# New column order, zero padding and norm order in an encoder step on eight cores; halo fix on Pool, other weight rows split

**Profiler page.** One profiled execution on the slowest core, in us unless ns is written; L12 is line 12 of the kernel. 1 busy time (PEld: TensorE's weight loads), 2 busy tenths in 40 slices (PEclk: granted clock), 3 DMA queues, 4 the chain that ended last, 5 costly groups with the idle time before them and its releaser, 6 DMA issues.

```text
span 289.6 us, 6664 instructions; the slowest of 8 cores (288.0 to 289.6 us)
## 1 busy us (share of the span) xinstructions
PE 278.5 (96%) x2432; PEld 257.7 (89%) x2432; DVE 242.8 (84%) x529; ACT 200.7 (69%) x380; POOL 50.3 (17%) x84
## 2 busy tenths in 40 slices
PE   7899999999999999999999989999999999999992
PEld 3899888998989888888999979999999999999991
DVE  5696397899798879875798984979999998999984
ACT  4896437677358888775949220989989878697910
POOL 0120250024076322000300001101000001114240
PEclk9599999999999999999999999999999999999998
DMA  6999999999956599329689996899999999899402
GB/s 118 328 312 338 289 317 307 306 307 283 328 209 220 218 269 313 148 96 266 231 234 317 273 298 240 223 262 297 320 335 328 317 321 326 213 319 310 162 0 79
DMA packets 23315, 75.15 MB, mean 259 GB/s; under 512 B 3597, under 2 KB 4269, under 8 KB 23284
## 3 DMA queue, kind: packets, MB, share of 16 engines
q1 hardware_dynamic: 22852, 73.75, 80.9%
q0 software_dynamic: 288, 0.70, 0.6%
q10 hardware_dynamic: 144, 0.29, 0.3%
HBM read 73.46 MB, written 1.27 MB: 258 GB/s over the span
## 4 chain that ended last, share of the span: by engine, by line
PE 55%; DVE 27%; ACT 7%; issue 6%; DMA 2%; DVEq 0%; SPq 0%; ACTq 0%
DVE w_lo L849 13%; PE ps L1279 10%; PE ps L1336 8%; PE ps L1263 8%; PE ps L1308 6%; PE ps L1289 5%; PE ps L1348 4%; PE ps L1232 3%; PE ps L1237 3%; ACT w_hi L606 3%; DVE cv L1056 2%; DMA w<-wkv 2%; PE ps L1402 2%; PE ps L1443 2%; PE ps L1425 1%
## 5 line engine op out<-in xcount | busy, mean ns | idle before, releaser
L606 ACT ACTIVATE w_hi<-w 128x1024 fp32r<-128x1024 f32 (+2 forms) x114 | 113.2, 1004 | 11.3 <-PE ps L1263 3.5
L849 DVE TENSOR_TENSOR w_lo<-w,w_hi 128x1024 bf16<-128x1024 f32 (+1 forms) x98 | 116.6, 1208 | 2.2 <-ACT w_hi L606 1.0
L1279 PE MATMUL ps<-hl,w_hi 128*128 128x280 f32 (+1 forms) x592 | 92.5, 301 | 1.4 <-DVEq L901 0.8
L1279 PEld LDWEIGHTS ps<-hl,w_hi 128*128 128x128 f32 x592 | 79.5, 188 | 5.4 <-issue 5.1
L1289 PE MATMUL ps<-b,w_lo 128*128 128x140 bf16 (+1 forms) x592 | 47.8, 225 | 0.0
L1289 PEld LDWEIGHTS ps<-b,w_lo 128*128 128x128 bf16 x592 | 36.4, 98 | 4.1
L616 ACT ACTIVATE tmp<-ps 128x140 f32<-128x140 f32 (+1 forms) x68 | 19.0, 281 | 20.3 <-PE ps L1289 19.6
L1336 PE MATMUL ps<-ghl,w_hi 128*128 128x280 f32 x176 | 25.6, 297 | 0.0
L1308 PE MATMUL ps<-a_op,w 128*128 128x142 f32 (+1 forms) x192 | 24.8, 286 | 0.1
L1308 PEld LDWEIGHTS ps<-a_op,w 128*128 128x128 f32 x192 | 23.7, 189 | 0.4 <-issue 0.4
L1336 PEld LDWEIGHTS ps<-ghl,w_hi 128*128 128x128 f32 x176 | 23.2, 189 | 0.0
(11 more groups left out here) (169 smaller groups left out, 407.0 us busy)
## 6 DMA issues: line engine op xcount, KB each, us to landing
w<-wall SPq DMA_DIRECT2D x124, 512.0 KB, 9.8
w<-wall SPq DMA_DIRECT2D x8, 384.0 KB, 9.3
w<-wkv SPq DMA_DIRECT2D x8, 256.0 KB, 8.1
x<-xt SPq DMA_DIRECT2D x3, 384.0 KB, 8.9
w<-ws SPq DMA_DIRECT2D x1, 512.0 KB, 16.9
x<-xfirst SPq DMA_DIRECT2D x2, 192.0 KB, 4.2
tab<-tabs SPq DMA_DIRECT2D x1, 384.0 KB, 12.3
y<-s_pa SPq DMA_DIRECT2D x1, 280.0 KB, 2.1
```

What stands on the lines that cost most here:

```text
L606: act.activation(high_part(n), raw(n), ACT.Copy).then_inc(w_hi_done, 1)
L849: dve.tensor_tensor(low_part(n), raw(n), high_part(n).bitcast(F32), ALU.subtract).then_inc(w_lo_done, 1)
L1279: pe.matmul(both_halves(n), high_part(slot)[:, P * k:P * k + P], hl[:, k], start=k == 0, stop=k == KT - 1, skip_group_check=True)
```

**Old kernel.**

| what | value |
|---|---|
| time, median of 3 | 291.06 us |
| the profiled execution's own time | 291.41 us |
| its span, core 1 (the slowest) | 289.6 us |
| span and mean granted clock, core 0 | 288.0 us, 0.998 |
| span and mean granted clock, core 1 | 289.6 us, 0.984 |
| PE / DVE / ACT / POOL busy, share of the span | 96% / 84% / 69% / 17% |
| chain that ended last | PE 55%, DVE 27%, ACT 7% |
| granted clock of core 1, 8 to 14 us from the start | 0.50 |

**Computes.**

```python
h = rms_norm(x, ln_mix_g)
u, vg, q, k, v, gates = split(h @ w_in)
A = gelu(u) * (w_s_masked @ layer_norm(gelu(vg)) + b_s)        # chunks of 128
B = window attention over 128, 16 query heads, 4 key heads, with sinks and distance penalty
x = x + (sigmoid(gA) * (A @ w_pa) + sigmoid(gB) * (B @ w_pb)) @ w_o
a, val = split(rms_norm(x, ln_ffn_g) @ w_up)
a_ext = concatenate([hist, a])                                  # two rows of history
c = b_conv + sum(w_conv[i] * a_ext[i:i + S] for i in range(3))
x = x + (gelu(c) * val) @ w_down
y = rms_norm(x, ln_final_g)
```

**Patch.** The columns become halo, share, halo, first chunk, second chunk: 140 wide everywhere, 138 in the down projection. A gate row is copied from PSUM as two overlapping pieces of 76 (152 columns), so the convolution works on 2 x 74. Pool applies `follows` and the history in two operations; DVE applied them in one. In the `o` stage the gain `ffn_g` goes from DVE to ACT, the residual becomes one operation, and the weight splits of three units on ACT and on DVE are issued inside the norm. Units `a` 3 and `val` 3, 4, 8, 12, 20 become split, `val` 10 becomes whole. At the start five zero products replace three, and two more follow once the first weights have landed.

```diff
-            "a": m < 4 or m > 20, "val": m % 4 == 0 or m < 4 or m > 20}.get(kind, False)
+            "a": m < 3 or m > 20, "val": m in (10, 16) or m < 3 or m > 20}.get(kind, False)
-IDLE = (7, 3, 2)
+IDLE = (7, 5, 2)
+HIGHS_IN_NORM = (UNIT["val", 0], UNIT["a", 1], UNIT["val", 1])
+LOWS_IN_NORM = (UNIT["a", 1], UNIT["val", 1], UNIT["a", 2])
...
-            return {"a": NF, "val": NF, "d": NG}.get(UNITS[n][0], NA)
+            return NG if UNITS[n][0] == "d" else NA
...
+            def look_back(f):
+                pool.wait_ge(*out_of(UNIT["a", f]))
+                looked_at = row_parts(f)[:, :, 0:HALO]
+                before = column("hist", 4 * f, 4).rearrange("p (c t) -> p c t", c=2)
+                pool.tensor_scalar(looked_at, looked_at, column("follows"), 1.0, ALU.mult, ALU.mult).then_inc(halo_kept, 1)
+                pool.wait_ge(halo_kept, f + 1)
+                pool.tensor_tensor(looked_at, looked_at, before, ALU.add).then_inc(row_step, 1)
...
-                pool.wait_ge(row_step, f + 1)
...
+            def scaled(m):
+                act.wait_ge(x1_ready, m + 1)
+                act.activation(xn[:, m, :], x1[:, m, :], ACT.Copy, scale=column("ffn_g", m)).then_inc(source["x1g"], 1)
...
                 if kind == "o" and m:
                     squares(m - 1, x1[:, m - 1, :], x1_ready, sq2_ready, acc2_step)
+                    scaled(m - 1)
...
                     squares(KT - 1, x1[:, KT - 1, :], x1_ready, sq2_ready, acc2_step)
+                    scaled(KT - 1)
+                    for i in HIGHS_IN_NORM:
+                        highs_ahead(i)
...
-                for to, a, b in WITH_GAP:
-                    last = dve.tensor_tensor(x1[:, m, to:to + b - a], first[:, a:b], other[:, a:b], ALU.add)
-                last.then_inc(x1_ready, 1)
+                dve.tensor_tensor(x1[:, m, :], first[:, 0:NA], other, ALU.add).then_inc(x1_ready, 1)
...
-                a = a_row[:, f % 2]
+                a = row_parts(f)
...
-                    dve.tensor_tensor(a[:, 0:NF], bank(n)[:, 0:NF], rstd2[:], ALU.mult).then_inc(evacuated[BANK_OF[n]], 1)
+                    dve.tensor_tensor(a, two_parts(bank(n)), two_parts(rstd2[:]), ALU.mult).then_inc(evacuated[BANK_OF[n]], 1)
...
-                dve.wait_ge(*out_of(n))
-                looked_at = a[:, F_HB:F_HB + 2 * (F_HS - F_HB)].rearrange("p (c t) -> p c t", c=2)[:, :, 0:HALO]
-                before = column("hist", 4 * f, 4).rearrange("p (c t) -> p c t", c=2)
-                dve.scalar_tensor_tensor(looked_at, looked_at, column("follows"), before, ALU.mult, ALU.add).then_inc(row_step, 1)
...
-                    dve.tensor_scalar(xn[:, m, :], x1[:, m, :], column("ffn_g", m), None, ALU.mult).then_inc(source["x1g"], 1)
                 if (kind, m) == ("a", 0):
-                    add_squares(KT - 1, sq2_ready, acc2_step, NF)
+                    add_squares(KT - 1, sq2_ready, acc2_step, NA)
+                    lows_ahead(LOWS_IN_NORM[0])
+                    lows_ahead(LOWS_IN_NORM[1])
                     mean_squares(1, mcol2)
-                    factor_rows(1, rstd2[:], rstd2_ready, 1)
+                    lows_ahead(LOWS_IN_NORM[2])
+                    factor_rows(1, ((rstd2[:, 0:NA], 0),), rstd2_ready)
...
                 idle_products(IDLE[1], UNUSED_BANK)
+                pe.wait_ge(w_in[0], 16)
+                idle_products(IDLE[2], UNUSED_BANK)
                 pe.wait_ge(row_by_act, 2)
```

More of the change, by code:

```diff
@@ L49 @@
 TOK = 384
-A_AT = HALO
+HA_AT = HALO + SHARE
+A_AT = HA_AT + HALO
 B_AT = A_AT + CHUNK
-HS_AT = B_AT + CHUNK
-S_AT = HS_AT + HALO
-NA = S_AT + SHARE
+NA = B_AT + CHUNK
+NG = NA - HALO
 XA_AT = H2C + CHUNK - HALO
[L57 to L65, removed]
+XTOK = A_AT
+CONV_STEP = B_AT - HALO
+CONV_IN = 2 * B_AT
+CONV_OUT = 2 * CONV_STEP
+NT = CONV_STEP + B_AT
 XQ = 16
@@ L263, in program @@
         bias = put(late, "bias", [P, DEEP, 2 * P])
-        a_op = put(late, "a_op", [P, KT, NF])
+        a_op = put(late, "a_op", [P, KT, NA])
         q = put(late, "q", [P, KT, P])
-        o = x1 = put(late, "o_x1", [P, KT, NF])
-        hl1 = put(late, "hl1", [P, KT * 2 * NA], F32R)
+        o = x1 = put(late, "o_x1", [P, KT, NA])
+        hl1 = put(late, "hl1", [P, KT, 2 * NA], F32R)
         s = pa = put(late, "s_pa", [P, KT, NA])
@@ L272, in program @@
         sc = put(late, "sc", [P, SC_DEEP, 2 * HALF])
-        a_row = put(rest, "a_row", [P, 2, F_HB - HALO + 2 * (NF - F_HB)])
+        a_row = put(rest, "a_row", [P, 2, CONV_IN])
         vv = put(rest, "vv", [P, ROWS_DEEP, NG])
-        cv = put(rest, "cv", [P, ROWS_DEEP, NG])
+        cv = put(rest, "cv", [P, ROWS_DEEP, CONV_OUT])
         gsrc = put(rest, "gsrc", [P, ROWS_DEEP, NG])
@@ L301, in program @@
         xa = sb("xa", [P, KT, NA])
-        xn = sb("xn", [P, KT, NF])
-        hl0 = sb("hl0", [P, KT * 2 * NF], F32R)
-        b0 = sb("b0", [P, KT, NF], BF16)
+        xn = sb("xn", [P, KT, NA])
+        hl0 = sb("hl0", [P, KT, 2 * NA], F32R)
+        b0 = sb("b0", [P, KT, NA], BF16)
         u = merged = x2 = sb("u_merged_x2", [P, KT, NA])
-        sq = sb("sq", [P, SQ, NF])
+        sq = sb("sq", [P, SQ, NA])
         acc = sb("acc", [P, TOK])
@@ L324, in program @@
         st = sb("st", [P, SC_DEEP, 3, 2])
-        tmp = sb("tmp", [P, 3, NF])
+        tmp = sb("tmp", [P, 3, NT])
         mb = sb("mb", [P, 2, NA])
-        rstd2 = sb("rstd2", [P, NF])
+        rstd2 = sb("rstd2", [P, NT])
+        rstd_a = sb("rstd_a", [P, NA])
         av = sb("av", [P, 2, NG])
@@ L334, in program, with two_parts, row_parts, conv_parts @@
         bs = row[:, ROW_BS:].rearrange("p (g t) -> p g t", g=GROUPS)
-        def views(width, src, hl, b):
-            return src[:, :, 0:width], hl[:, 0:KT * 2 * width].rearrange("p (k t) -> p k t", k=KT), b[:, :, 0:width]
+        OPERANDS = {"xn": (xn, hl0, b0), "a": (a_op, hl1, b1), "o": (o, hl0, b0), "merged": (merged, hl1, b1),
+                    "x1g": (xn, None, None), "x1n": (a_op, hl0, b0)}
         def halves_of(hl):
-            return hl.rearrange("p k (h t) -> p k h t", h=2)
-        OPERANDS = {"xn": views(NA, xn, hl0, b0), "a": views(NA, a_op, hl1, b1), "o": views(NA, o, hl0, b0),
-                    "merged": views(NA, merged, hl1, b1), "x1g": (xn[:], None, None), "x1n": views(NF, a_op, hl0, b0)}
+            return hl[:].rearrange("p k (h t) -> p k h t", h=2)
+        def two_parts(row):
+            return bass.AP(tensor=row.tensor, offset=row.offset, ap=[list(row.ap[0]), [CONV_STEP, 2], [1, B_AT]])
+        def row_parts(f):
+            return a_row[:, f % 2].rearrange("p (c t) -> p c t", c=2)
+        def conv_parts(f):
+            return cv[:, f % ROWS_DEEP].rearrange("p (c t) -> p c t", c=2)
         LATER = {"u": u, "gb": gate_b, "ga": gate_a, "pa": pa}
@@ L560, in _ @@
                 pool.wait_ge(x_in[X_PIECE[k]], 16)
-                pool.tensor_copy(xa[:, k, :], x[:, k, XA_AT:XA_AT + NA]).then_inc(xa_kept, 1)
-            pool.wait_ge(zeroed, 5)
+                pool.tensor_copy(xa[:, k, HA_AT:NA], x[:, k, XA_AT:SC])
+                pool.tensor_copy(xa[:, k, 0:HA_AT], x[:, k, SC:SC + HA_AT]).then_inc(xa_kept, 1)
+            pool.wait_ge(zeroed, 7)
             factor(0, rcol, mcol)
@@ L590, in _ @@
                 if kind == "a":
+                    look_back(m)
                     keep_tail(m)
@@ L622, in whole_out @@
                 if kind == "q":
-                    act.activation(q[:, m], bank(n)[:, A_AT:HS_AT], ACT.Copy)
-                    act.activation(qx[:, m, 0:HALO], bank(n)[:, 0:HALO], ACT.Copy)
-                    last = act.activation(qx[:, m, HALO:XTOK], bank(n)[:, HS_AT:NA], ACT.Copy)
+                    act.activation(q[:, m], bank(n)[:, A_AT:NA], ACT.Copy)
+                    last = act.activation(qx[:, m, 0:XTOK], bank(n)[:, 0:XTOK], ACT.Copy)
                 else:
@@ L713, in begin_convolution @@
                     act.wait_ge(g_ready, f - ROWS_DEEP + 1)
-                act.activation(cv[:, f % ROWS_DEEP], a_row[:, f % 2, 0:NG], ACT.Identity, bias=column("conv_b", f), scale=column("conv_w", f))\
+                act.activation(conv_parts(f), row_parts(f)[:, :, 0:CONV_STEP], ACT.Identity, bias=column("conv_b", f), scale=column("conv_w", f))\
                     .then_inc(conv_begun, 1)
             def gelu_gates(f):
-                pair = cv[:, f % ROWS_DEEP:f % ROWS_DEEP + 2, :]
+                pair = cv[:, f % ROWS_DEEP:f % ROWS_DEEP + 2, 0:NG]
                 act.wait_ge(conv_step, 2 * f + 4)
@@ L740, in squares, with highs_ahead @@
                 act.activation(sq[:, k % SQ, 0:src.shape[-1]], src, ACT.Square).then_inc(done, 1)
+            def scaled(m):
+                act.wait_ge(x1_ready, m + 1)
+                act.activation(xn[:, m, :], x1[:, m, :], ACT.Copy, scale=column("ffn_g", m)).then_inc(source["x1g"], 1)
+            def highs_ahead(n):
+                for c in slots_ahead(n, AHEAD_HI):
+                    weight_high(c)
             for n in range(EARLY, len(UNITS)):
```

(89 more changed lines are left out.)

27 lines of the change are left out of this document (13 added, 14 removed).

**Estimate beforehand.** PE was taken to bound the kernel where the change acts, with DVE as full in the feed-forward. Savings of 4.5 us less 1.2 us taken back for DVE gave 291.06 - 4.5 + 1.2 = 287.8 us, range 285.8 to 290.2.

**After the run.** The kernel now needs 1.5% more time.

| what | before | after |
|---|---|---|
| time, median | 291.16 us (4 runs, 291.01 to 291.36) | 295.75 us (4 runs, 295.26 to 313.51) |
| ratio | 1 | 1.0151, 95% interval 1.0133 to 1.0169 |
| profiled execution: time, slowest span | 291.41 us, 289.6 us | 295.79 us, 294.0 us |
| PE / DVE / ACT / POOL busy | 96 / 84 / 69 / 17% | 95 / 84 / 71 / 25% |

The kernel is 1.5% slower, where 1.1% faster had been forecast. In one run after (313.51 us) and in many later ones some cores had a lower granted clock; ratios use the undisturbed runs alone (after: three, median 295.71 us), and where a kernel has none, spans and stretches of its undisturbed cores are given and said to be such.

What follows compares the result with a forecast made beforehand.

Steps and rivals of the forecast that it cites:

- The halo operation leaves with 4.8 us: On DVE: dropping the halo operation frees 4.8 us, leaving 3 us more DVE work, for which 1.2 us was taken back.
- 2.4 us of it in the norm's idle time: In the norm: about 2.4 of DVE's 3 us more work falls in idle time, the rest where DVE is full.
- Five more split units save 1.2 us: On PE: a split unit costs 1.82 us against 2.05 whole, so five more net save 1.2 us.
- Two columns fewer save 1.3 us: Gate, value and down units on PE: two columns of 142 (140 in down) are 1.4%, estimated at 1.3 us.
- The o stage gives 1.3 us: In the o stage: DVE loses eight gains and eight residual halves, so PE regains 1.3 of its 1.65 us idle.
- More zero products bring slow cores over, 0.7 us: At the start: more zero products bring some cores running at a low clock over to the faster start, 0.7 us.
- ACT should get the row no later than now: In the gate rows: Pool's two operations start right after the row is out, so ACT gets it no later.
- The way to a slower kernel that had been named as the strongest: Feed-forward: 7 us of rests and rows unpaid, Pool makes ACT 0.3 us late over 22 rows; about 293 us; slower 0.09.

**Why the prediction was wrong.**

**The cause of the loss.** A split unit's weights are divided by ACT and DVE, and DVE's part, the weight rest, takes 1.2 us. The change splits five units more (net: `a` 3 and value rows 3, 4, 8, 12, 20 split, 10 whole), and DVE, which was already full in the gate and value rows, pays for it. With the table of whole units put back and everything else of the change kept, a core took 289.3 us where a core with the same start took 294.0 in the changed kernel. Of these 4.7 us, 4.2 lie between the first mean-square product and the last down product; the rest lies at the end, where cores differ by as much. The slowest core's whole span had grown by 4.4 us. The loss came in two places. From the norm's factor to the first down product the kernel took 72.7 us, 69.9 with the table put back and 70.3 before. Between the mean squares and the factor it took 4.1 us, 2.6 with the table put back and 2.3 before. That it is DVE's part of the splits was shown for the first of the two by shortening four weight rests alone, 3.2 us of DVE work with PE's and ACT's work unchanged: that stretch fell from 72.7 to 70.4 us.

**"The halo operation leaves with 4.8 us": the step that failed.** The sum took the 22 halo operations at their busy time and let them pay for most of the splits, so that DVE had 3 us more work, priced at 1.2 us. The operation stood between two convolution taps of which the second waits for the first. Taps with it took 0.75 us before, without it 0.77 in the changed kernel, and 0.79 when it was put back, which lengthened neither the stretch to the first down product (72.5 us, 72.7 without) nor the time. It freed next to nothing. DVE's extra work was therefore the whole 7 to 8 us of weight rests, rows and wider pieces, not 3.

**"2.4 us of it in the norm's idle time."** The idle time was there but not at the place where the rests were put. Two stand ahead of the read of the mean squares and made it 1.4 us late (+1.96 us against +0.54 from the products' start). The third ran beside Pool's power, which took 1.64 us and not 0.72; where only that happened, the stretch was 2.6 us and not 2.4. PE stood 1.46 us. Taking the rests out of the norm was worse still, 298.5 us: the split unit `a` 3 then held PE 3.0 us behind them.

**"Five more split units save 1.2 us."** The size was right per unit (1.81 against 2.05 us of PE) and worth nothing, since PE waited for value rows instead, 3.6 us against 0.2.

**"Two columns fewer save 1.3 us."** Between the norm's factor and the first down product 0.4 us came (70.3 to 69.9 us with the old table), with 0.7 us of waits for value rows against 0.2. In the down products 0.3 to 0.4 us came only with the halo on DVE (33.0 us against 33.3 to 33.4 before); with Pool's halo they took 33.5.

**"The o stage gives 1.3 us."** Right in kind, 1.0 us: from the first mean-square product to the last took 145.9 us and not 146.9, the same in every variant. PE's idle time from 160 us to the last mean-square products fell from 1.65 to 0.90 us and did not vanish.

**"More zero products bring slow cores over, 0.7 us."** Wrong in sign for the slowest core. With the old number of them the changed kernel took 294.71 us, not 295.71; the intervals overlap at their ends, so the size is rough. The forecast had looked at one kind of slow core. Before, three cores idled 0.8 to 1.6 us just ahead of the first real product and had a granted clock of 0.50 to 0.62 from 8 to 12 us; in the changed kernel no core has that, and with the old number put back two cores had it again (0.50 to 0.67). The three cores whose products are fast from about 6 us on now reach the first mean-square product at 25.4 to 26.1 us, where before such cores took 26.9 to 28.5. On the other five cores the granted clock is 1.00, before and after, and yet products take twice as long up to about 13 us. There seven zero products take 3.17 us where three took 1.46, and the first mean-square product starts at 28.7 to 29.1 us, where it had started at 26.7 to 28.0. These cores set the time. Products at the start of core 3 after (late), of core 7 with the old number (late), and of core 6 after (early):

```profile
7.56 3.17 PE L1240 MATMUL ps<-zeros 128*128 128x512 bf16 x7
10.17 1.20 PE L1264 MATMUL ps<-xg_hi,w_hi 128*128 128x384 f32 x2
```

```profile
7.57 1.46 PE L1240 MATMUL ps<-zeros 128*128 128x512 bf16 x3
8.47 1.20 PE L1262 MATMUL ps<-xg_hi,w_hi 128*128 128x384 f32 x2
```

```profile
6.08 1.68 PE L1240 MATMUL ps<-zeros 128*128 128x512 bf16 x7
7.92 0.59 PE L1264 MATMUL ps<-xg_hi,w_hi 128*128 128x384 f32 x2 [0.17 <-DVE row L952]
```

**"ACT should get the row no later than now."** It got it later, 0.79 us behind the row against 0.43. With the halo put back on DVE the kernel took 294.79 us and not 295.71; 0.2 us of that came between the norm's factor and the first down product and 0.5 us in the down products. The two intervals overlap (1.0101 to 1.0144 and 1.0133 to 1.0169), so the size of this part is not settled. The way to a slower kernel that had been named as the strongest was that splits which nothing pays for meet rows that Pool makes late. Pool's lateness is about a fifth of the loss; the splits that nothing paid for were the cause.

What stays open: put back one at a time, and taken by stretches, the table gives 4.2 us, the zero products about 1.0 and the halo 0.7, and the o stage had given 1.0 back; that makes 4.9 us, where the slowest span grew by 4.4. The other 0.5 us would be what the narrower columns and the rest of the change gave. Whether the parts add up is not shown: no variant with all three put back was run, and the time to the first mean-square product differs by up to 3.7 us between the cores of one execution (25.4 to 29.1 us).

**What to carry to other kernels.**

Busy time taken off an engine counts only if the engine's next instruction then starts earlier; look at the starts on both sides of the operation, not at its mean. On an engine that is full, work for another engine's benefit must be paid for in such starts. Filler put into an idle stretch belongs behind the short operation that others wait for, not ahead of it. And a change at the start is judged on the core that starts latest, not on the one whose trace shows the low clock.

**What the runs showed of the hardware.**

- Small Pool operations took longer beside a weight rest. The 4-column tail copy took 0.18 to 1.18 us; one began 0.08 us behind a weight rest's start and ended with it (227.77 and 227.73). The power on two columns took 0.72 us with no rest beside it (in the kernel before, and with the rests taken out of the norm) and 1.64 beside one, in all the others. The Trainium skill, GPSIMD Engine Reference, section Specifications, says that GpSimd's SBUF interfaces are shared with VectorE, with contention from DVE instructions that have two SBUF inputs. A weight rest is such an instruction, and for it the traces agree. A tap has two SBUF inputs too, and beside taps Pool's halo multiply stayed at 0.27 to 0.32 us; beside a rest, with the rests taken out of the norm, the same multiply took 1.31.
- A granted clock of 1.00 in the record does not say that products run at full speed in the first 13 us. Core 3 after had 1.00 in every slice there, and its zero products took 3.17/7 = 0.45 us each; core 6, also 1.00, took 1.68/7 = 0.24. The Trainium skill, TensorE: Matmul & The Clock Gate, Part 1, section What's actually happening, says that the number of slow products at a kernel's start varies from run to run; here it varied between cores of one execution.
